# Mixture of experts: a finished group is scattered behind both up products of the next group's second expert

**Profiler page.** How to read it: one execution, slowest core, us unless ns; L and a number is a source line. 1 busy time by engine, 2 the same in 40 slices (tenths; PEclk the granted TensorE clock), 3 DMA queues, 4 the chain that set the end, 5 groups by cost and what they waited for, 6 DMA issues and landing times.

```text
span 2170.8 us, 29217 instructions
## 1 busy us (share of the span) xinstructions
PE 2121.6 (98%) x11050; PEld 1783.8 (82%) x11050; DVE 1474.5 (68%) x1981; ACT 1207.8 (56%) x1653; POOL 3.2 (0%) x10
## 2 busy tenths in 40 slices
PE   8999999998999999999899999999999999999999
PEld 5788887778878887877898889888887888898887
DVE  7875578886767557888866557965567655576554
ACT  4454467774655456777545446764458544545443
POOL 0000000000000000000000000000000000000000
PEclk9999999999999999999999999999999999999999
DMA  6445689995425568998455554565542655555552
GB/s 259 166 172 184 194 287 357 356 353 199 136 78 177 199 207 313 349 357 336 155 175 196 192 193 137 181 217 194 184 158 75 214 189 188 162 197 178 192 194 97
DMA packets 124124, 453.19 MB, mean 209 GB/s; under 512 B 14033, under 2 KB 14161, under 8 KB 123217
## 3 DMA queue, kind: packets, MB, share of 16 engines
q1 hardware_dynamic: 122976, 445.92, 59.0%
q0 software_dynamic: 720, 5.24, 0.7%
q10 hardware_dynamic: 288, 0.16, 0.0%
HBM read 450.22 MB, written 1.05 MB: 208 GB/s over the span
## 4 chain that ended last, share of the span: by engine, by line
PE 83%; DVE 10%; DMA 3%; ACT 3%; issue 1%; SPq 0%; ACTq 0%; DVEq 0%
PE bank L319 22%; PE bank L321 22%; PE bank L320 22%; DVE w_lo L292 5%; PE bank L312 3%; PE bank L313 3%; PE bank L314 3%; DMA raw<-in_stream 3%; ACT w_hi L285 1%; PE bank L673 1%; PE bank L440 1%; PE bank L2657 1%; DVE scr L1911 1%; PE bank L1113 1%; PE bank L958 1%
## 5 line engine op out<-in xcount | busy, mean ns | idle before, releaser
L292 DVE TENSOR_TENSOR w_lo<-raw,w_hi 128x1024 fp32r<-128x1024 f32 x824 | 983.4, 1222 | 488.4 <-ACT w_hi L285 483.3
L285 ACT ACTIVATE w_hi<-raw 128x1024 fp32r<-128x1024 f32 x824 | 858.2, 1058 | 642.7 <-PE bank L321 512.9
L319 PE MATMUL bank<-w_hi,x_hi 128*128 128x512 f32 x1088 | 426.9, 392 | 1.6 <-DVE x_lo L581 1.0
L320 PE MATMUL bank<-w_lo,x_hi 128*128 128x512 f32 x1088 | 423.5, 389 | 0.0
L321 PE MATMUL bank<-w_hi,x_lo 128*128 128x512 f32 x1088 | 423.4, 389 | 0.0
L319 PE MATMUL bank<-w_hi,c_hi 128*128 128x512 f32 x890 | 347.9, 391 | 3.6 <-issue 2.1
L321 PE MATMUL bank<-w_hi,c_lo 128*128 128x512 f32 x890 | 346.4, 389 | 0.0
L320 PE MATMUL bank<-w_lo,c_hi 128*128 128x512 f32 x890 | 346.4, 389 | 0.0
L319 PEld LDWEIGHTS bank<-w_hi,x_hi 128*128 128x128 f32 x1088 | 205.5, 189 | 43.1 <-DVE x_lo L581 1.2
L321 PEld LDWEIGHTS bank<-w_hi,x_lo 128*128 128x128 f32 x1088 | 205.3, 189 | 42.5
L320 PEld LDWEIGHTS bank<-w_lo,x_hi 128*128 128x128 f32 x1088 | 205.6, 189 | 40.9
(11 more groups left out here) (405 smaller groups left out, 1860.5 us busy)
## 6 DMA issues: line engine op xcount, KB each, us to landing
raw<-in_stream SPq DMA_DIRECT2D x838, 512.0 KB, 4.3
ln_rows<-in_ln POOLq DMA_DIRECT2D x4, 1024.0 KB, 4.9
scr<-in_s SPq DMA_DIRECT2D x3, 512.0 KB, 8.6
w_room<-in_window SPq DMA_DIRECT2D x1, 1024.0 KB, 15.9
x<-in_x POOLq DMA_DIRECT2D x1, 1024.0 KB, 6.8
out_x<-x SPq DMA_DIRECT2D x4, 256.0 KB, 2.4
par<-in_par SPq DMA_DIRECT2D x1, 730.0 KB, 13.4
x_room<-in_xt SPq DMA_DIRECT2D x2, 256.0 KB, 4.1
```

Source lines behind the costliest of these rows:

```text
L285: nc.scalar.activation(w_hi[:, n % RING, :], raw[:, n % RING, :], ACT.Copy).then_inc(hi_done, 1)
L292: nc.vector.tensor_tensor(w_lo[:, n % RING, :], raw[:, n % RING, :], w_hi[:, n % RING, :].bitcast(F32), ALU.subtract).then_inc(lo_done, 1)
L319: nc.tensor.matmul(out, xh, hi, start=start, stop=False)
L320: nc.tensor.matmul(out, xh, lo, start=False, stop=False)
```

**Timings so far.**

| what | before |
|---|---|
| measured time, median of 3 | 2173.08 us |
| span of the profiled execution | 2170.8 us |
| TensorE matmul busy (PE) | 2121.6 us, 98% of the span |
| VectorE busy (DVE) | 1474.5 us, 68% |
| ScalarE busy (ACT) | 1207.8 us, 56% |
| bytes read by DMA from HBM | 450.22 MB, 208 GB/s over the span |
| granted TensorE clock | 1.00 in the mixtures' experts |
| 365.15 to 436.2 us (four experts of the first mixture) | PE 69.77 of 71.05 us, DVE 62.66, ACT 54.10, DMA 355 GB/s |

**Task.**

```python
top_group = jnp.argmax(grp_score, axis=-1)
in_group = (jnp.arange(N_EXPERTS) // EXPERTS_PER_GROUP)[None, :] == top_group[:, None]
_, idx = lax.top_k(jnp.where(in_group, sel, -jnp.inf), TOP_K)
...
gates = jnp.sum(jax.nn.one_hot(idx, N_EXPERTS, dtype=F32) * w[..., None], axis=1)
h = jax.nn.silu(jnp.einsum('td,edf->etf', xt, w1)) * jnp.einsum('td,edf->etf', xt, w3)
h = h * gates.T[:, :, None].astype(h.dtype)
y = jnp.einsum('etf,efd->td', h, w2)
```

**Modification.** On TensorE alone, the scatter of the finished group is issued behind both halves of the `h3` product of the next group's second expert, and ahead of the down product of the expert before, where it stood between the `h1` and the `h3` product. No instruction is added or dropped, and the other engines' programs stay as they are. It acts at three places in each of the two mixtures; the last group's scatter, at the end of a mixture, is not touched.

```diff
                 up(u, 1, H1, "h1")
                 for tt in range(visits):
                     after(H1[tt], ("act", ("silu", st, u, tt)))
-                if pos and e == 1:
-                    scatter(pos - 1, 0)
-                    scatter(pos - 1, 1)
                 up(u, 0, H3, "h3")
                 up(u, 1, H3, "h3")
                 for tt in range(visits):
                     after(H3[tt], ("dve", ("h", st, u, tt)))
+                if pos and e == 1:
+                    scatter(pos - 1, 0)
+                    scatter(pos - 1, 1)
                 if u:
                     down(u - 1, 0)
```

**Forecast.** TensorE was taken as nearly always at work, the weight stream just ahead. Per mixture 2.6 us of new waits less 1.4 returned leaves 1.2, 2.4 for two, put at 1.9 slower with shrinking waits: 2175 us, range 2170.5 to 2179.

**Outcome.** The edit hardly moved the run time (+0.28%).

The changed kernel takes 2179.44 us (median of 8 runs, 2176.97 to 2181.46) against 2173.62 us (2170.55 to 2176.3) for the kernel before: 5.8 us more, a ratio of 1.0028 with a 95% interval of 1.0018 to 1.0038. It is slower by more than 0.2%, and the time lies 0.4 us above the predicted range; the sentence on the other side had 2178.3 us.

A forecast was written before the change was run, and what follows sets the result against it.

The forecast's parts named there:

- the sentence on the other side: Strongest case against the forecast: new waits pass through whole, nothing is returned, 2178.3 us, slower by 5.2 us.
- the new waits: At three second experts' h3 products, TensorE waits for h_lo: 0.86, 0.62 and 1.13 us, 2.6 us per mixture.
- the return: Earlier h3 and VectorE gate should remove waits at the next expert's h3; 1.4 us returned per mixture.
- shrinking waits: Some further waits in a group may shrink as the stream gets ahead, taking 2.4 us slower to 1.9.

**Why the prediction was wrong.**

- **The main cause.** The scatter used to stand in the time in which ScalarE and VectorE read the previous expert's turned `h` out of its bank, VectorE's `h_lo` last, and it writes other banks. With it moved, TensorE has the `h3` product next, the second expert's other up product, which writes that very bank and must wait for `h_lo`. Six such waits appeared, 6.3 us together, and the kernel took 5.8 us longer. With the scatter left at its new place and the wait alone taken away, by turning `h` into a bank that is free then, the kernel took 2172.43 us against 2172.59 for the kernel before (1.0000, 0.9991 to 1.0009); the same bank in the kernel before, with the scatter at its old place, changed nothing that can be measured (2173.56 us; 1.0005, 0.9995 to 1.0014). So the exposed wait is the whole loss, to within the 2 us of these intervals.

- **What was right.** That the waits appear was forecast, from the ends of the three `h_lo` subtractions and the starts of the scatters: 0.86, 0.62 and 1.13 us were worked out for the first mixture, 0.85, 0.61 and 1.52 came. The second mixture was taken to be the same, 2.6 us; there 0.85, 1.23 and 1.27 came. So the new waits were put 1.1 us too low, 5.2 for 6.3 us. The forecast held `h_lo` in its old place, but in the first mixture's third group it began 3.88 us behind the turn of `h` (443.20 less 439.32) where it had begun 3.49 behind (439.54 less 436.05); why it came later stays open. The Trainium skill, page "PSUM — Partial Sum Buffer", section "Engine vs sequencer instructions", says that matmuls start and complete in program order. The trace agrees: after the change VectorE had the scatter's `y_lo` done at 294.46 us (start 293.18 plus 1.28), TensorE stood idle from the matmul at 296.39 to the one at 297.47, and the scatter began only at 303.00, behind the whole `h3` product.

- **The step that failed: the return.** The prediction had 1.4 us per mixture returned, and some more by shrinking waits, because `h3` and with it the gate on VectorE, which multiplies `h3` into `h`, would end earlier, so that the next expert's `h3` would find its `h_lo` ready. That much happened: the waits of 0.55 and 0.73 us at the third experts of the first mixture's first two groups fell to 0.13. But the expert behind those then waited 1.24 us instead of 0.44, and 1.01 instead of 0.38. Over both mixtures only 0.6 of the 6.3 us of new waits came back net (the twelve experts' stretches grew by 5.7 us), where the forecast had counted on 3.3 us (5.2 us of new waits, 1.9 us of loss). In the second mixture little stood there to be returned: its third experts had waited 0.13, 0.35 and 0.68 us and came down to 0.14 at most, while its fourth experts waited 1.41, 0.98 and 0.84 us against 1.38, 1.18 and 0.60 before.

- **Why it was not returned.** The chain of waits of the kernel after, 318 to 337 us, says what the fourth expert's wait was made of (start, us, what):

```profile
317.92 0.24 PE bank L321
...
318.68 1.06 ACT w_hi L285
...
319.76 2.91 DVE w_lo L292 x3
...
323.17 1.22 DVE w_lo L292
324.39 0.66 DVE hidden_buf L1253
325.05 2.28 DVE w_lo L292 x2
...
327.49 5.70 DMA raw<-in_stream
...
333.21 1.07 ACT w_hi L285
...
334.30 1.23 DVE w_lo L292
335.53 0.61 DVE c_lo L1260
...
336.27 0.47 PE bank L319
```

  Here `hidden_buf` on VectorE is the gate, `w_hi` the rounding of a weight tile, `w_lo` VectorE's part of it, and `c_lo` is `h_lo`. The chain that made the third expert wait in the kernel before is the same from the gate on, but not ahead of it:

```profile
304.02 0.24 PE bank L321
...
304.29 0.75 DVE hidden_buf L1253
305.04 2.28 DVE w_lo L292 x2
...
307.48 5.43 DMA raw<-in_stream
...
312.93 1.07 ACT w_hi L285
...
314.02 1.23 DVE w_lo L292
315.25 0.61 DVE c_lo L1260
...
315.99 0.47 PE bank L319
```

  There the second expert's gate waited 0.34 us for the end of `h3` on TensorE. In the kernel after, the third expert's gate waits for no `h3`: VectorE comes to it straight from weight tiles, which go back over ScalarE to the third expert's own `h1`. An earlier `h3` does not shorten that. In the first mixture the time from the third expert's last `h1` matmul to the fourth's first `h3` matmul was 18.1, 18.3 and 18.5 us in the three groups before (315.21 to 333.35, 386.56 to 404.82, 457.63 to 476.14) and 18.5, 18.3 and 18.3 after (317.76 to 336.27, 390.04 to 408.36, 462.55 to 480.82). In that time, less TensorE's own work, lie the waits of both experts, so what the third no longer waits, the fourth does. It was so too with the scatter moved and `h` turned into the free bank: the third experts of the first mixture waited 0.14 us at most, the fourth ones 1.03, 0.95 and 1.15. I had followed the loop as far as the wait that it ended in, and not once round.

- **What lies behind it.** With the moved scatters left out altogether, 14.5 us of matmul, the kernel took only 4.8 us less than before (2167.83 us; 0.9976, 0.9967 to 0.9985), and TensorE waited for `h_lo` of every one of the first mixture's twelve experts with one slot tile. TensorE and the weight stream are nearly level here, so a wait that goes at one expert tends to come back at a later one. That the wait moves from the third expert to the fourth was read from the chain and these times; no run changed that loop by itself.

- **The rival.** That the loss came of the stream, held while the scatter runs behind `h3`, was tested by the same kernel, with `h` turned into a free bank: ScalarE's longest wait for TensorE to free a tile was 3.9 us there as in the changed kernel, and the loss was gone all the same. With half of each scatter put back ahead of `h3` the time was 2173.81 us (1.0009, 1.0000 to 1.0018), which fits the exposed wait better but does not exclude the rival.

- **The range.** The prediction was 2175 us, with a range of 2170.5 to 2179; that ended 0.4 us below the measured median, 2179.44, since it leaned on the return; without a return the sum from the same rows was 2178.3 us, and slower by over 0.2%, as it came, was given a chance of 0.20. That this sum lies within 1.2 us of the measured median is partly luck: the new waits were 1.1 us larger than it had them, and 0.6 us came back.

**What to carry to other kernels.**

Work whose inputs are long ready is worth most where the engine would otherwise wait: before moving it, ask what stands next in program order and when that is ready. A new wait can be read off two rows, the end of the producer and the start of what covered it. A wait that the same move should shorten elsewhere must be followed once round its loop, to the next point where the engines meet; where two limits are nearly level, count the new wait whole and the return as nothing until the loop shows otherwise.

**What the runs showed of the hardware that was not expected.**

Little stood out. From issue to landing, the loads of 512 KB tiles in the first mixture's chains of waits took 5.3 to 5.8 us before the change and 5.5 to 6.3 us after, and the granted clock was 1.00 in the experts' stretches both times. In the one profiled execution of the kernel without the moved scatters TensorE idled 1.99 us ahead of the matmul at 475.97 us, and 1.5 us after that start the granted clock fell to the lower of its two levels, 1.2 GHz, for some 3.5 us (0.53 on average from 477.5 to 481 us, eight matmuls some 0.43 us apart), and then rose again. That the idle time made it fall was not tested; it cost 1.6 us there.
